# Attention's sums of squares and the squared decay by other operations, and a planner with other durations

**Profiler page.** How to read it: one execution, slowest core, us unless ns; L and a number is a source line. 1 busy time by engine, 2 the same in 40 slices (tenths; PEclk the granted TensorE clock), 3 DMA queues, 4 the chain that set the end, 5 groups by cost and what they waited for, 6 DMA issues and landing times.

```text
span 1403.8 us, 26365 instructions; the slowest of 8 cores (1398.9 to 1403.8 us)
## 1 busy us (share of the span) xinstructions
PE 1357.8 (97%) x7330; PEld 655.6 (47%) x7330; DVE 1020.6 (73%) x1862; ACT 969.3 (69%) x2116; POOL 412.9 (29%) x759
## 2 busy tenths in 40 slices
PE   6978999999999999999999999999999999999996
PEld 2434444544445444444445444454444544444442
DVE  5577688677788776797767887678787777687564
ACT  4688777667777676687765678756787666678741
POOL 4334444335542344332332231112312012111200
PEclk9989999999999999999999999999999999999998
DMA  9999889998999999998999758755566355544452
GB/s 172 179 201 211 134 132 160 173 180 184 199 183 162 223 198 225 196 211 195 241 239 225 204 143 240 207 150 162 176 208 166 113 187 169 149 136 135 136 187 75
DMA packets 120669, 251.47 MB, mean 179 GB/s; under 512 B 13520, under 2 KB 13648, under 8 KB 119632
## 3 DMA queue, kind: packets, MB, share of 16 engines
q0 software_dynamic: 46368, 89.94, 41.6%
q1 hardware_dynamic: 74160, 159.86, 36.7%
HBM read 301.91 MB, written 37.75 MB: 242 GB/s over the span
## 4 chain that ended last, share of the span: by engine, by line
PE 91%; ACT 3%; issue 2%; DVE 2%; DMA 1%; POOL 0%; DVEq 0%; SPq 0%; ACTq 0%; POOLq 0%
PE PS L631 68%; PE PS L639 14%; PE PS L822 1%; PE PS L784 1%; PE PS L787 1%; PE PS L682 1%; PE PS L820 1%; PE PS L679 1%; PE PS L839 1%; PE PS L805 1%; DMA GA<-xt 1%; PE PS L589 1%; ACT BB L724 0%; ACT L724 0%; PE PS L555 0%
## 5 line engine op out<-in xcount | busy, mean ns | idle before, releaser
L631 PE MATMUL PS<-HT,WS 128*128 128x512 bf16 x3584 | 836.4, 380 | 5.7 <-DVE XR L864 1.9
L631 PEld LDWEIGHTS PS<-HT,WS 128*128 128x128 bf16 x3584 | 346.8, 98 | 386.3 <-issue 13.9
L621 POOL DMA_DIRECT2D WS<-wpk x305 | 167.4, 552 | 406.2 <-PE PS L631 275.2
L668 DVE SCALAR_TENSOR_TENSOR XC<-XA,PAR,XC 128x512 f32<-128x512 f32 x192 | 141.5, 743 | 1.5 <-DVE DP L906 0.4
L631 PE MATMUL PS<-SG,WS 128*128 128x512 bf16 x512 | 115.3, 379 | 0.0
L631 PE MATMUL PS<-SGB,WS 128*128 128x512 bf16 x512 | 114.8, 379 | 0.0
L530 POOL TENSOR_TENSOR SMALL<-SMALL,NHALF 128x4 f32<-128x4 f32 (+1 forms) x102 | 107.7, 1056 | 11.9 <-PE PS L631 0.4
L788 DVE TENSOR_TENSOR ATT<-PS,MSK 128x512 bf16<-128x512 f32 x64 | 44.2, 690 | 88.7 <-PE PS L787 80.6
L529 POOL TENSOR_SCALAR SMALL<-SMALL 128x4 f32<-128x4 f32 (+1 forms) x102 | 47.5, 465 | 190.5 <-ACT JNK L827 101.7
L810 ACT ACTIVATE SBF<-ST,G 128x128 bf16<-128x128 f32 x192 | 76.1, 396 | 22.8 <-DVE ST L814 17.3
L765 ACT ACTIVATE SGB<-PS 128x512 bf16<-128x512 f32 x64 | 38.2, 597 | 72.6 <-PE PS L631 69.3
(11 more groups left out here) (131 smaller groups left out, 2351.4 us busy)
## 6 DMA issues: line engine op xcount, KB each, us to landing
WS<-wbf SPq DMA_DIRECT2D x335, 256.0 KB, 3.6
WS<-wpk POOLq DMA_DIRECT2D x305, 256.0 KB, 10.8
XR<-x SPq DMA_DIRECT2D x60, 512.0 KB, 7.7
wbf<-WS SPq DMA_DIRECT2D x80, 256.0 KB, 8.9
y<-XR SPq DMA_DIRECT2D x31, 512.0 KB, 5.2
HT<-xt POOLq DMA_DIRECT2D x7, 1024.0 KB, 12.4
WR<-wpk POOLq DMA_DIRECT2D x8, 256.0 KB, 17.7
GA<-xt SPq DMA_DIRECT2D x2, 512.0 KB, 6.8
```

The source lines that it names most:

```text
L621: P.emit("pool", lambda e: e.dma_start(out=W.phys[:, :], in_=dram["wpk"][k]), [], [W], dma_sem=s_ws[1], cost=560.0, nbytes=1 << 19, after= ...
L631: P.emit("pe", lambda e, k=k: e.matmul(ps.f32, W.phys[:, k * 128:(k + 1) * 128], src(k), start=(k == 0), stop=(k == 7)), [W] + src_bufs(k) ...
L668: dve(lambda e, k=k: e.scalar_tensor_tensor(C[:, :], X[:, k:k + TT], par(P_CW + 8 * k + m), C[:, :], ALU.mult, ALU.add), [bX, bC, b_PAR], ...
```

**Starting point.**

| | before |
|---|---|
| time, median of 3 | 1404.53 us |
| profiled execution, its own time | 1405.57 us |
| its span (slowest core) | 1403.8 us |
| spans of the 8 cores | 1398.9 to 1403.8 us |
| TensorE matmul busy | 1357.8 us (97%) |
| VectorE busy | 1020.6 us (73%) |
| ScalarE busy | 969.3 us (69%) |
| GpSimd busy | 412.9 us (29%) |
| chain that ended last | TensorE 91%, ScalarE 3%, VectorE 2%, issue 2%, DMA 1% |
| TensorE's longest waits | on VectorE's KT (L745) 11.1 us in 3, on VectorE's SS (L564) 9.4 us in 2 |
| granted clock, mean by core | 0.989 to 0.992 |

**Task.**

```python
h = rms_norm(x, norm_g); z = h @ w_in          # (B, S, 8192), split in eight
# branch A: conv, then a linear recurrence
log_a = -LRU_C * gate_r * softplus(-lam)
a = exp(log_a)
mult = sqrt(-expm1(2.0 * log_a))               # = sqrt(1 - a*a)
u = mult * gate_i * xf                          # h_t = a_t h_{t-1} + u_t
out_a = (h_lru * silu(ga)) @ proj_a
# branch B: chunked gated attention, 8 heads of 128
o = hgrn2_chunked(q, k, v, log_f)
o = rms_norm(o, hg_norm_g)                      # mean of squares over a head's 128 columns
out_b = (o * silu(gb)) @ proj_b
x = x + (g_a * out_a + g_b * out_b) @ w_out
return rms_norm(x, final_norm_g)
```

**Change tried.** In `att_b` the four squares of 128 columns, each with its sum by ScalarE's accumulator, become one square of 512 columns into a float32 buffer and a VectorE sum along rows. In `lru_unit` the decay's square is taken as the square of the decay, after its exponential, in place of a second exponential. KEEP, the factor of VectorE's cumulative sum (L725), becomes bfloat16. The planner's lags and three of its durations are set to other numbers.

```diff
 class Prog:
-    HOP = {"pe": 240.0, "act": 150.0, "dve": 150.0, "pool": 120.0, "sp": 100.0}
+    HOP = {"pe": 270.0, "act": 220.0, "dve": 180.0, "pool": 150.0, "sp": 100.0}
+    OWN = {"pe": 0.0, "act": 200.0, "dve": 180.0, "pool": 150.0, "sp": 0.0}
...
         if a.eng == b.eng:
-            return 0.0 if a.eng == "pe" else 80.0
+            return self.OWN[a.eng]
         return self.HOP[a.eng]
...
-        KEEP = sb("KEEP", [128, TT], F32)
+        KEEP = sb("KEEP", [128, TT], BF16)
...
-        r_JNK = ring("JNK", 1, [128, 512], BF16)
+        r_JNK = ring("JNK", 1, [128, 512], F32)
...
 def rsqrt_small(c0, w, n, bs, bias=0.0):
-            pool(... ALU.pow), [bs, b_NH], [bs], 60.0 + 220.0 * w, bias=bias)
+            pool(... ALU.pow), [bs, b_NH], [bs], 160.0 + 220.0 * w, bias=bias)
...
 def lru_unit(tile, m):
-            act(lambda e: e.activation(M[:, :], A[:, :], AF.Exp, scale=dp(m), bias=dp(m)), [bA, b_DP], [bM], 700.0, T_LE)
             act(lambda e: e.activation(A[:, :], A[:, :], AF.Exp, scale=dp(48 + m), bias=dp(48 + m)), [bA, b_DP], [bA], 700.0, T_LE)
+            act(lambda e: e.activation(M[:, :], A[:, :], AF.Square), [bA], [bM], 520.0)
             act(lambda e: e.activation(M[:, :], M[:, :], AF.Ln, bias=1.0, scale=-1.0), [bM], [bM], 530.0, T_LE)
...
 def att_b(tile, m):
-                    act(... AF.Copy, scale=G3[:, m, n:n + 1]), [bcur, b_G3[m]], [bSB], 250.0, bias=AB)
+                    act(... AF.Copy, scale=G3[:, m, n:n + 1]), [bcur, b_G3[m]], [bSB], 292.0, bias=AB)
...
-            for n in range(4):
-                act(lambda e, n=n: e.activation(J[:, CS[n]], po.f32[:, CS[n]], AF.Square, accum_out=SMALL[:, c0 + n:c0 + n + 1]), [po], [bJ, bs], 400.0, bias=AB)
+            act(lambda e: e.activation(J[:, :], po.f32, AF.Square), [po], [bJ], 520.0, bias=AB)
+            dve(lambda e: e.tensor_reduce(SMALL[:, c0:c0 + 4], J[:, :].rearrange("p (h v) -> p h v", h=4), mybir.AxisListType.X, ALU.add), [bJ], [bs], 600.0, bias=AB)
             rs = rsqrt_small(c0, 4, 128, bs, AB)
```

More of the change, by code:

```diff
@@ L529, in rsqrt_small @@
             pool(lambda e: e.tensor_scalar(SMALL[:, c0:c0 + w], SMALL[:, c0:c0 + w], 1.0 / n, EPS, ALU.mult, ALU.add), [bs], [bs], 300.0, bias=bias)
-            pool(lambda e: e.tensor_tensor(SMALL[:, c0:c0 + w], SMALL[:, c0:c0 + w], NHALF[:, 0:w], ALU.pow), [bs, b_NH], [bs], 60.0 + 220.0 * w, bias=bias)
+            pool(lambda e: e.tensor_tensor(SMALL[:, c0:c0 + w], SMALL[:, c0:c0 + w], NHALF[:, 0:w], ALU.pow), [bs, b_NH], [bs], 160.0 + 220.0 * w, bias=bias)
             return SMALL[:, c0:c0 + w]
@@ L809, in att_b @@
                 if n in inter:
-                    act(lambda e, n=n, cur=cur: e.activation(SB[:, n, :], cur, AF.Copy, scale=G3[:, m, n:n + 1]), [bcur, b_G3[m]], [bSB], 250.0, bias=AB)
+                    act(lambda e, n=n, cur=cur: e.activation(SB[:, n, :], cur, AF.Copy, scale=G3[:, m, n:n + 1]), [bcur, b_G3[m]], [bSB], 292.0, bias=AB)
                 if n < n_kv:
```

**Outcome.** The edit saved 0.55% of the run time.

The changed kernel takes 1396.92 us (median of 5) against 1404.74 us for the kernel before on the same chip: a ratio of 0.9945, 95% interval 0.9931 to 0.996, some 7.8 us less. Its profiled execution took 1396.53 us with a span of 1395.0 us on the slowest core.

What follows compares the result with a forecast made beforehand. TensorE was taken to bound the kernel, with time to take only at its ends. From 1404.5 us, some 4 us less (fill 3 to 4, tail under 1, middle about 0) gave about 1401 us, range 1390 to 1413.

Steps and rivals of the forecast that it cites:

- TensorE bounds the kernel, and only the ends have time to give: Whole kernel: TensorE busy 1047.6 of 1050 us between 280 and 1330 us; idle 16.8 us before and 16.2 us after.
- The middle, put at about 0: Between 280 and 1330 us: relief of ScalarE there worth about 0, as neither ScalarE nor VectorE is the limit.
- ScalarE loses 92 us and ends near 62%: Whole kernel: 80 us less from the wide squares, 12 us less from the replaced exponential; ScalarE near 62% busy.
- The 12 us for the second exponential: In `lru_unit`: the exponential that becomes a square falls from 0.80 to about 0.62 us, 12 us less on ScalarE.
- In the fill 8 us less of ScalarE's work give back 3 to 4 us: From 35 to 280 us: some six heads at 1.4 us less ScalarE work each shorten TensorE's waits by 3 to 4 us.
- The new order can cost or give several microseconds, not to be signed: In the fill: new durations move the order on every engine, costing or giving several microseconds, sign unknown.

**Why the prediction was right in its outcome and wrong in its reason.**

It forecast 1401 us, 3.5 us faster, in a range of 1390 to 1413; measured were 1396.9 us, some 7.8 us faster.

The main cause of the gain is the order in which the planner puts the instructions, and not that ScalarE has less to do. With all old operations and ScalarE as busy as before (970.9 us), the new lags and durations and the four squares planned at 314 ns each in place of 400 gave 1399.6 us, a ratio of 0.9965 (0.995 to 0.998), where the whole change gave 0.9945 (0.9931 to 0.996). Neither half of the change gave it alone: the new numbers with the old operations stood at 0.9993 (0.9983 to 1.0002), and the new operations under the old numbers made the kernel slower, a mean span of 1412.0 us against 1402.3 on the same four cores. What the operations add in a good order, some 0.2%, is not settled, since the two intervals overlap.

Below, the kernel is cut at the same matmuls of the dense groups in every version: the fill from the 80th to the 641st, the middle to the 5201st, the drain to the last, and the end behind it.

- **TensorE bounds the kernel, and only the ends have time to give.** Right for the most part. Counted between the same dense matmuls, the gain was 3.9 us in the fill, 1.7 in the drain and 0.8 at the end. The middle, put at about 0, gave 1.8: TensorE was held there for ScalarE's copy of the state for 5.7 us before and 3.6 after, though other holds can take the place of this one. In the drain, core 1 waited three times before (1.9, 0.6 and 0.5 us) and for 1.4 and 0.2 us after. A busy share hides most of this: a matmul's recorded duration (0.38 us) outlasts the spacing of 0.22 by 0.16 us, and only what a hold has beyond that shows as idle. The spacing of starts shows all of it.
- **ScalarE loses 92 us and ends near 62%.** Wrong: it lost 36.3 us (969.3 to 933.0) and ended at 67%. The step that failed is the pricing by summed durations. It put the four squares and their reads at 120.1 us against 39.7 for the wide one, but on one engine they overlap: a square and its read hold ScalarE for 0.25 us, though they last 0.27 and 0.20, so four in a row take 1.00 us; the wide square takes 0.48 to 0.50. That is 64 x 0.5 = 32 us and not 80. The 12 us for the second exponential hardly came at all: the square that replaces it is read by the next operation, which starts 0.72 us after it, as late as behind the exponential, so the first unit's four operations take 2.87 us in place of 2.85, and all 64 units' (overlaps counted once, core 1) 156.3 us in place of 159.1. The Trainium skill, in "Perfetto Trace Analysis", section "Optimizing Scalar/DVE Operations", says of the fixed cost of an instruction's data access that its latency in a profile is about twice the time that it keeps the engine busy, because the write acknowledgement overlaps with the next instruction. This trace agrees that such a tail overlaps, with 4 x (0.27 + 0.20) = 1.88 us of durations in 1.00 us; no run here prices the fixed cost by itself.
- **In the fill 8 us less of ScalarE's work give back 3 to 4 us.** The size came out (3.9) by luck, since the reason did not. With the old operations, the new numbers and the squares planned at 314 ns the fill took 157.0 us, and with the new operations under the old lags 166.0, against 160.5 before and 156.6 after. About half of it is the size of one place: in the kernel before, the third block-diagonal matmul stood in the middle of a dense group and waited 2.5 us there for the cast on VectorE that it reads. With only that matmul moved behind the group, the old kernel's fill was 2.0 us shorter and its ratio 0.9987 (0.9977 to 0.9997).
- **The new order can cost or give several microseconds, not to be signed.** This was the term that decided, and it was left at 0. It stayed inside the range because the range was wide. Which numbers matter could have been seen: the old plan had 80 ns of lag within ScalarE and 250 ns for the copy of the state, while in the traces an operation that reads the one before it starts 0.20 us after the 0.52 that this one holds the engine, and the copy holds it for 0.29 us. With the new operations and only ScalarE's lags and that copy corrected, the middle went from 1094.6 to 1085.9 us.

Order and work go together. With the new numbers and the old operations the four squares were planned as a chain of 2.2 us, and the time stayed at 0.9993 of the old, with a wait of 5.7 us in the fill for the scaled attention output. With the old four squares put in a row in the changed kernel's order, it became 1.0044 (1.0031 to 1.0057), and TensorE was held 16.5 us in the middle for the copies of the state behind them. The kernel before had spread those squares around the copies and was held 5.7 us. The Trainium skill, in the same section of "Perfetto Trace Analysis", says that breaking up instructions may let work complete sooner where ScalarE or VectorE is not saturated but causes bubbles on other engines. No run here tests that alone: these two kernels differ in their whole order, and the one wide square of the changed kernel, not broken up, held TensorE for 3.6 us.

What stays open: why the new plan's order is better in each place but these, since one plan number (400 to 314 for a square) moved the time from 1404.9 to 1399.6 us, and how much of such a move is a better fit and how much a lucky order. The end was 11.9 to 13.9 us by core before and 11.9 on every core traced after; with the old operations and the new numbers it was 11.9 too, so it does not need the new operations.

**What to carry to other kernels.**

Where a program plans its order from assumed durations, an edit's price is the work it removes and the order that it makes, and here the second was the larger and came with either sign: re-measure the plan's lags and durations together with the operations, and test each half alone. Take what an instruction costs its engine from the spacing of starts, not from its recorded duration, and compare two orders between the same matmuls, not at the same times.

**What the runs showed of the hardware that had not been expected.**

- A wait in the fill cost more than itself on some cores. In the kernel before, TensorE waited 2.5 us inside a dense group, and on core 1 the 26 matmuls behind it took 7.46 us, against 5.77 us for the same 26 with the one matmul moved. The mean granted clock from 16 to 60 us was 0.96 there, so a part of it ran at 1.2 and not 2.4 GHz, and 1.00 on this core after the change. It is not so everywhere: of the kernel before, cores 3, 5 and 6 took 7.3 to 7.5 us too, but cores 0, 2, 4 and 7 took 5.77 behind waits of 1.1 to 2.6 us; and in the changed kernel cores 2, 3, 6 and 7 stood at 0.93 from 16 to 40 us, so they paid earlier. The windows of core 1 (the clock stands before the last two columns), the kernel before and then the changed one:

```profile
16.00:60.00 44.00, 39.90 (x171) 16.91 (x171) 31.89 (x61) 25.51 (x39) 14.89 (x32) 0.96 1.07 173
```

```profile
16.00:60.00 44.00, 41.24 (x186) 17.95 (x185) 31.86 (x63) 26.47 (x41) 15.75 (x36) 1.00 1.07 174
```

- KEEP in bfloat16 left VectorE's cumulative sum as it was, 1216 ns before and 1215 after. In the groups by line of the changed kernel:

```profile
L726 DVE TENSOR_TENSOR_SCAN BB<-KEEP,BB 128x512 f32<-128x512 bf16 x64 | 77.5, 1215 | 3.3 <-ACT BB L725 3.3
```
